# Split fp32r products for three of four SSM input units, the frame table behind the lambda table, and the SSM steps moved in TensorE's order

## The edit

Three of the four input units use the split: ScalarE rounds the unit and the two rows of hT into fp32r, VectorE takes the remainders of both (`split_u`), and TensorE does three matmuls for each product. The three units move behind more query units (places 5, 8, 11). The frame table is built in a loop of its own behind the lambda table, and only then comes head 0 on VectorE. The spread of C goes behind head 0. On TensorE the two lambda turns, the drive, the own drive and the readout move forward. The rounded parts lie in the space of nine later units, which are therefore loaded later.

```diff
-U_UNIT = [0, 3, 6, 9]
-Q_UNIT = [1, 2, 4, 5, 7, 8, 10, 11]
+U_UNIT = [0, 5, 8, 11]
+Q_UNIT = [1, 2, 3, 4, 6, 7, 9, 10]
...
+uh_hi = sb("uh_hi", [P, KT - 2, SEQ], F32R, offset=at["free"])
+uh_lo = sb("uh_lo", [P, KT - 2, SEQ], F32R, offset=at["free"] + 12288)
+uw_hi = sb("uw_hi", [P, 2, 1024], F32R, offset=at["free"] + 24576)
+raw_lo = sb("raw_lo", [P, RING, 1024], F32R, offset=at["raw"])
...
-            if u in range(U_SLOT, U_SLOT + L_BBD):
-                load_unit(U_LATE + u - U_SLOT)
-            if u == K_UNIT[3]:
+            if u == 10:
+                load_unit(U_LATE)
+            if u in range(19, 23):
+                for n in range(2):
+                    load_unit(U_LATE + 1 + 2 * (u - 19) + n)
+            if u == K_UNIT[3] + 1:
...
+        def split_uh(i):
+            k = slice(2 * i - 2, 2 * i)
+            hT_ready(act, 2 * i + 1)
+            nc.scalar.activation(uh_hi[:, k, OWN:], hT[:, 2 * i:2 * i + 2, 0:SEQ - OWN], COPY)
+            nc.scalar.activation(uh_hi[:, k, 0:OWN], hT[:, 2 * i:2 * i + 2, SEQ - OWN:], COPY).then_inc(uh_hi_done, 1)
+        def split_uw(i):
+            landed(act, U_UNIT[i])
...
+            nc.scalar.activation(uw_hi[:, i % 2, :], raw[:, U_UNIT[i] % RING, :], COPY).then_inc(uw_hi_done, 1)
...
-                act.wait_ge(lam_built, 1)
+                act.wait_ge(frame_built, 1)
...
+        def split_u(i):
+            k = slice(2 * i - 2, 2 * i)
+            dve.wait_ge(uh_hi_done, i)
+            TT(uh_lo[:, k, OWN:], hT[:, 2 * i:2 * i + 2, 0:SEQ - OWN], uh_hi[:, k, OWN:].bitcast(F32), ALU.subtract)
+            TT(uh_lo[:, k, 0:OWN], hT[:, 2 * i:2 * i + 2, SEQ - OWN:], uh_hi[:, k, 0:OWN].bitcast(F32), ALU.subtract).then_inc(uh_lo_done, 1)
+            dve.wait_ge(uw_hi_done, i)
+            slot = U_UNIT[i] % RING
+            TT(raw_lo[:, slot, :], raw[:, slot, :], uw_hi[:, i % 2, :].bitcast(F32), ALU.subtract).then_inc(uw_lo_done, 1)
+
+        split_u(1)
         dve.wait_ge(frow_mm, 1)
...
         for l in range(WIN.bit_length() - 1):
+            if l == 0:
+                split_u(2)
+            elif l == 4:
+                split_u(3)
             grow_tables(l)
...
+        for l in range(OWN.bit_length() - 1):
+            grow_frame(l)
+        nc.vector.sem_inc(frame_built, 1)
         pre(0)
         post(0)
+        for ri in range(2):
+            for g2 in range(2):
...
+                TS(cbd[rows, ri, :, c], c_nat[rows, ri, :, :], (1.0, -1.0)[ri], None, ALU.mult).then_inc(c_spread, 1)
...
         for h in range(1, N_HEADS - 1):
+            if h == 1:
+                read_drive()
             pre(h)
             post(h)
             if h == 1:
-                read_drive()
                 sum_windows()
...
         def u_unit(u):
+            i = U_UNIT.index(u)
+            if i:
+                pe.wait_ge(uw_lo_done, i)
+                pe.wait_ge(uh_lo_done, i)
+                for t in range(TOK):
+                    for k in range(2):
+                        rows, c = (slice(None), 2 * i - 2 + k, slice(P * t, P * t + P)), slice(512 * k, 512 * k + 512)
+                        mm = mm3(ps[:, B_SSM + t, :], uh_hi[rows], uh_lo[rows], uw_hi[:, i % 2, c], raw_lo[:, u % RING, c],
+                                 False, i == 3 and k == 1)
+                mm.then_inc(unit_used, 1)
+                return
...
             elif h == 1:
-                turn_lam(1)
-            elif h == 6:
+                drive()
+            elif h == 2:
+                own_drive()
+            elif h == 5:
                 readout()
             own_unit(K_UNIT[h] + 1, h_own_rows, None)
+            if h == 0:
+                turn_lam(0)
             if h == N_HEADS - 1:
                 scores(h)
             own_unit(K_UNIT[h] + 2, h_own_rows, None)
-            if h == 0:
-                turn_lam(0)
-            elif h == 1:
-                drive()
-            elif h == 2:
-                own_drive()
             if h < N_HEADS - 1:
                 scores(h)
+            if h == 0:
+                turn_lam(1)
```

More of the change, by code:

```diff
@@ L186, in build @@
     xh_p = [xh[:, 2 * (j % 2):2 * (j % 2) + 2, 512 * (j // 2):512 * (j // 2) + 512] for j in range(4)]
-    late = (free_p + bbd_p + tmp_p + xhi_p + bbT_p + bb_p + decay_p + raw_p[0:2] + e1_p + raw_p[2:3] + lam_p + cbd_p + raw_p[3:]
+    late = (free_p + bbd_p + tmp_p + xhi_p + bbT_p + bb_p + decay_p + e1_p + raw_p[0:2] + lam_p + cbd_p + raw_p[2:]
             + qd_p + pk_p + bias_p + xh_p + whi_p + zt_p)
     LATE = len(late)
-    L_BBD, L_TMP, L_XHI, L_BBT, L_BB, L_DECAY, L_E1, L_LAM, L_CBD = 9, 10, 11, 13, 14, 15, 18, 21, 25
-    L_RAW = (16, 17, 20, 26, 27, 28, 29, 30)
+    L_BBD, L_TMP, L_XHI, L_BBT, L_BB, L_DECAY, L_E1, L_LAM, L_CBD = 9, 10, 11, 13, 14, 15, 16, 20, 24
+    L_RAW = (18, 19, 25, 26, 27, 28, 29, 30)
     L_QD, L_BIAS, L_XH, L_WHI, L_ZT = 31, 33, 34, 38, 40
-    LATE_ORDER = [*range(L_XH), *range(8), *range(L_XH, L_ZT), *range(8, 16), *range(L_ZT, LATE)]
+    FREE = [8, *range(8)]
+    LATE_ORDER = [*FREE, *range(L_BBD, L_XH), *FREE[:8], *range(L_XH, L_ZT), FREE[8], *range(L_BBD, 16), *range(L_ZT, LATE)]
     while len(LATE_ORDER) < N_UNITS - U_LATE:
         LATE_ORDER.append(LATE_ORDER[len(LATE_ORDER) - LATE])
+    uh_hi = sb("uh_hi", [P, KT - 2, SEQ], F32R, offset=at["free"])
+    uh_lo = sb("uh_lo", [P, KT - 2, SEQ], F32R, offset=at["free"] + 12288)
+    uw_hi = sb("uw_hi", [P, 2, 1024], F32R, offset=at["free"] + 24576)
+    raw_lo = sb("raw_lo", [P, RING, 1024], F32R, offset=at["raw"])
     junk = sb("junk", [P, 1024], offset=at["wT"])
@@ L201, in build @@
     bt = sb("bt", [P, 4, PAIRS, SSM_GROUP], offset=at["u_sb"] + 4096)
-    c_nat = sb("c_nat", [P, 2, PAIRS, SSM_GROUP], offset=at["u_own"])
+    c_nat = sb("c_nat", [P, 2, PAIRS, SSM_GROUP], offset=at["ga"])
     junk2 = sb("junk2", [P, 1024], offset=at["wT"] + 4096)
@@ L250, in build @@
     u_copied = sem("u_copied"); u_zeroed = sem("u_zeroed"); tables_seeded = sem("tables_seeded"); spread_zeroed = sem("spread_zeroed")
-    bb_done = sem("bb_done"); bb_spread = sem("bb_spread"); c_spread = sem("c_spread"); lam_built = sem("lam_built")
+    uh_hi_done = sem("uh_hi_done"); uw_hi_done = sem("uw_hi_done"); uh_lo_done = sem("uh_lo_done"); uw_lo_done = sem("uw_lo_done")
+    bb_done = sem("bb_done"); bb_spread = sem("bb_spread"); c_spread = sem("c_spread"); lam_built = sem("lam_built"); frame_built = sem("frame_built")
     decay_set = sem("decay_set")
@@ L371, in load_unit @@
                 sp.wait_ge(unit_used, U_LATE + last + 1)
+            elif place < 8:
+                sp.wait_ge(unit_used, U_UNIT[-1] + 1)
             elif place == L_BBD:
@@ L435, in _ @@
                 load_bias((u - K_UNIT[3]) // 3 + 2)
-            if u in range(U_SLOT, U_SLOT + L_BBD):
-                load_unit(U_LATE + u - U_SLOT)
-            if u == K_UNIT[3]:
+            if u == 10:
[4 more added lines that the diff above has]
+            if u == K_UNIT[3] + 1:
                 load_unit(U_LATE + L_BBD)
                 load_unit(U_LATE + L_TMP)
-            if u == K_UNIT[4] + 1:
+            if u == K_UNIT[4]:
                 for n in range(L_XHI, L_BBT):
                     load_unit(U_LATE + n)
-            if u == K_UNIT[5] + 1:
+            if u == K_UNIT[5]:
                 load_unit(U_LATE + L_BBT)
-            if u == K_UNIT[6]:
+            if u == K_UNIT[5] + 2:
                 load_unit(U_LATE + L_BB)
-            if u == K_UNIT[7]:
+            if u == K_UNIT[6] + 2:
                 load_unit(U_LATE + L_DECAY)
@@ L546, in _ @@
         nc.scalar.activation(prm[:, 17, :], prm[:, 2, :], ACT.Exp).then_inc(prep_act, 1)
+        def split_uh(i):
[5 more added lines that the diff above has]
+            landed(act, U_UNIT[i])
+            if i > 2:
+                act.wait_ge(unit_used, U_UNIT[i - 2] + 1)
+            nc.scalar.activation(uw_hi[:, i % 2, :], raw[:, U_UNIT[i] % RING, :], COPY).then_inc(uw_hi_done, 1)
+        split_uh(1)
         act.wait_ge(args_ready, 1)
@@ L576, in drain_gate @@
             half = slice(256 * (n % 2), 256 * (n % 2) + 256)
+            if n == 0:
+                act.wait_ge(c_spread, 4)
             nc.scalar.activation((ga, gs)[n // 2][:, half], ps[:, g % 2, 0:256], ACT.Tanh, scale=0.5).then_inc(drained_act, 1)
@@ L620, in copy_u @@
             act.wait_ge(bb_done, 2)
-            act.wait_ge(c_spread, 4)
             nc.scalar.activation(u_own[:, :], ps[0:OWN, B_SSM, :], COPY).then_inc(u_copied, 1)
@@ L657, in _ @@
                 act.wait_ge(prep_act, 2)
+                split_uw(1)
                 set_decay()
+            if u == 3:
+                split_uh(2)
+                split_uw(2)
             if u == 8:
@@ L663, in _ @@
                 nc.scalar.activation(nlam[:, 2:4], nlam[:, 0:2], ACT.Exp).then_inc(prep_act, 1)
+                split_uh(3)
+                split_uw(3)
             if u == U_UNIT[-1] + 1:
@@ L676, in _ @@
                     copy_uT()
-                if h == 1:
```

(30 more changed lines are left out.)

## The computation

```python
h = rmsnorm(x, g_mix[layer])
proj = h @ w_in[layer]
q, k, v, u, gate_a, gate_s = jnp.split(proj, SPLITS, axis=-1)
attn = diff_attention(q, k, v, rel_bias, lam, subln_g[layer], lam_init)
y = s5_ssm(u, ...)          # s[t] = lam_b * s[t-1] + B u[t];  y = Re(C s) + d u
z = jax.nn.gelu(y) @ w_glu[layer]
...
mixed = jax.nn.sigmoid(gate_a) * attn + jax.nn.sigmoid(gate_s) * ssm
x = x + mixed @ w_out[layer]
h = rmsnorm(x, g_mlp[layer])
x = x + jnp.square(jax.nn.relu(h @ w1[layer])) @ w2[layer]
```

## Where the time went without the edit

| what | value |
|---|---|
| time, median of 3 | 266.39 us (266.26 to 266.62) |
| profiled execution | 268.79 us |
| its span on the slowest core | 267.0 us (263.9 to 267.0) |
| TensorE matmul busy | 258.9 us, 97% |
| VectorE busy | 120.0 us, 45% |
| ScalarE, GpSimd busy | 62.0 us, 31.2 us |
| granted TensorE clock, slowest core | 0.989 |
| VectorE idle before head 0's maximum | 3.44 us, for the scores |
| VectorE, one operation of 128x1024 floats (lambda table, last step) | 1.22 us |
| spread of C into `cbd` on VectorE (L884) | 1.24 us, from 27.65 us |
| readout on TensorE (L1396) starts | 134.97 us |

### Profiler output for the unedited kernel

The page is one execution under the profiler, slowest core; times in us unless marked ns, Lnnn a source line. Parts: engine busy times, 40 slices in busy tenths (PEclk is TensorE's granted clock), DMA queues, the critical chain, the costliest instruction groups (busy, mean ns, idle before and its releaser), DMA issues.

```text
span 267.0 us, 4213 instructions; the slowest of 8 cores (263.9 to 267.0 us)
## 1 busy us (share of the span) xinstructions
PE 258.9 (97%) x1636; PEld 148.8 (56%) x1636; DVE 120.0 (45%) x310; ACT 62.0 (23%) x131; POOL 31.2 (12%) x39
## 2 busy tenths in 40 slices
PE   7999999999999999999999999999899999999992
PEld 7954344447485655455465567788636556533330
DVE  0667999994104989889553231111212211210002
ACT  2473021226141113131182233211311011000002
POOL 7000000030101011317151001410000000000000
PEclk9999999999999999999999889999999999999999
DMA  5799999489999998878769979962999999999961
GB/s 144 228 261 276 240 307 344 119 277 303 325 322 297 271 339 251 240 205 248 251 212 327 339 250 304 330 232 56 300 311 330 347 336 348 347 299 321 317 199 39
DMA packets 22603, 72.02 MB, mean 270 GB/s; under 512 B 3096, under 2 KB 3352, under 8 KB 22584
## 3 DMA queue, kind: packets, MB, share of 16 engines
q1 hardware_dynamic: 21952, 70.94, 84.2%
q10 hardware_dynamic: 632, 0.82, 1.3%
HBM read 70.83 MB, written 0.92 MB: 269 GB/s over the span
## 4 chain that ended last, share of the span: by engine, by line
PE 91%; DMA 5%; ACT 1%; DVE 0%; issue 0%; SPq 0%
PE ps L1278 23%; PE ps L1309 21%; PE ps L1449 13%; PE ps L1253 8%; DMA xh<-x 3%; PE ps L1322 3%; PE ps L1221 3%; PE ps L1223 3%; PE ps L1222 3%; PE ps L1334 3%; PE ps L1256 3%; PE ps L1432 2%; DMA raw<-units 2%; PE ps L1287 1%; PE ps L1371 1%; PE ps L1359 1%
## 5 line engine op out<-in xcount | busy, mean ns | idle before, releaser
L1309 PE MATMUL ps<-hT,raw 128*128 128x512 f32 x128 | 56.5, 594 | 0.0
L1309 PEld LDWEIGHTS ps<-hT,raw 128*128 128x128 f32 x128 | 24.2, 190 | 30.5 <-issue 30.5
L489 POOL TENSOR_TENSOR bias<-bias,mask 128x512 f32<-128x512 f32 x8 | 13.5, 1690 | 114.3 <-DMA bias<-frow_dram 114.3
L1278 PE MATMUL ps<-raw,hT 128*64 128x256 f32 x192 | 24.0, 391 | 0.0
L1253 PE MATMUL ps<-raw,hT 128*128 128x512 f32 x48 | 21.7, 601 | 0.0
L1278 PEld LDWEIGHTS ps<-raw,hT 128*64 128x64 f32 x192 | 12.7, 138 | 8.7 <-issue 3.0
L1253 PEld LDWEIGHTS ps<-raw,hT 128*128 128x128 f32 x48 | 8.8, 190 | 12.8 <-issue 12.0
L502 POOL TENSOR_TENSOR xh_lo<-xh,xh_hi 128x512 fp32r<-128x512 f32 x8 | 12.6, 1582 | 28.4 <-ACT xh_hi L610 28.4
L1228 PE MATMUL ps<-ident 128*128 128x128 f32 x82 | 12.8, 321 | 1.8 <-POOL ident L476 1.8
L899 DVE CUSTOM_DVE_ANT_0 Pm<-ps,bias 128x512 f32<-128x512 f32 x8 | 5.5, 690 | 19.2 <-PE ps L1322 19.2
L1198 DVE SCALAR_TENSOR_TENSOR fr<-ps,x_rs 128x256 f32<-128x256 f32 x8 | 3.4, 425 | 23.8 <-PE ps L1287 23.8
(11 more groups left out here) (304 smaller groups left out, 402.2 us busy)
## 6 DMA issues: line engine op xcount, KB each, us to landing
raw<-units SPq DMA_DIRECT2D x36, 512.0 KB, 9.2
late_free<-units SPq DMA_DIRECT2D x26, 512.0 KB, 12.8
late_raw<-units SPq DMA_DIRECT2D x16, 512.0 KB, 11.8
late_lam<-units SPq DMA_DIRECT2D x8, 512.0 KB, 11.5
xh<-units SPq DMA_DIRECT2D x6, 512.0 KB, 6.6
xh<-x SPq DMA_DIRECT2D x4, 512.0 KB, 8.4
bias<-frow_dram SPq DMA_DIRECT2D x32, 64.0 KB, 4.1
late_xhi<-units SPq DMA_DIRECT2D x4, 512.0 KB, 11.4
```

Of the source, the lines that this page charges most:

```text
L489: nc.gpsimd.tensor_tensor(bias[:, h % 2, :], bias[:, h % 2, :], mask[:, :], ALU.add).then_inc(bias_masked, 1)
L1278: mm = MM(ps[OWN * e:OWN * e + OWN, group_bank(g), 0:256].rearrange("p (n v) -> p n v", v=P), rows[:, k, :], columns[:, :, e, :], start=(i ...
L1309: mm = MM(ps[:, B_K, :], raw_of(u)[:, k // 4, c], hT[:, k, :], start=(k == 0), stop=(k == KT - 1))
```

## On the chip

The kernel now needs 4.1% more time.

The changed kernel takes 278.9 us (median of 4, 275.9 to 292.2) against 266.5 us, a ratio of 1.041 with an interval from 1.031 to 1.052. The ratios here, and the times given for the experiments, leave out executions that a low clock on a whole die had lengthened, as the one of 292.2 us; the median of 278.9 contains it.

A forecast was written before the change was run, and what follows sets the result against it. TensorE was taken to bound the kernel from 16 us on. Sum: 266.4 - 4.86 (split) + 3.1 (head 0's wait) + 4.7 (readout's wait) = 269.3, with 0.3 for small lambda-turn waits 269.6 us, range 266.6 to 272.0.

The forecast's parts named there:

- the clock's term in the sum: TensorE behind the two waits: lost clock could add to the time; named without a size and not summed.
- The split units without a wait of TensorE: Z stage: split matmuls follow each other 0.23 us apart; remainders charged to VectorE, no TensorE wait before these units summed.
- Saving by the split: Three input units on TensorE: 5.45 us each for the split matmuls instead of 7.07, saving 4.86 us.
- A wait of about 3.1 us before head 0's turn: TensorE, there at 70.5 us, waits about 3.1 us for VectorE's combine matrix, estimated at 73.6 us.
- A wait of about 4.7 us before the readout: Readout behind the turn ending at 124.4 us; last state product ends at 129.1, so TensorE waits about 4.7 us.
- The strongest way to the other side: First wait closes, faster last three state products leave 1.5 us of the second: about 263.4 us; no separate chance given.

## Looking back

### Why the direction was right and the time too low

The main cause: the new order makes TensorE wait for VectorE twice, 3.05 us before the turn of head 0 (the frame table now comes ahead of head 0 on VectorE) and 4.75 us before the readout (placed one head earlier, before VectorE has its states), on the slowest core, and with each wait TensorE falls to a low clock, which costs 4.8 us more there. With VectorE's old order around heads 0 and 1, the old place of the readout and the old place of head 7's bias load, and all else of the change kept, the kernel went from 1.041 to 1.0032 of the time before. The forecast was 269.6 us; the time was 278.9.

The step that failed is the clock's term in the sum: the forecast named lost clock behind the waits and put it at nothing, and it came to 4.8 us on the slowest core. A second term at nothing, TensorE's waits before the split units, came to 1.9 us. The waits themselves were forecast, which is why the direction was right.

- *"Lost clock behind the waits could add to it."* This was named and left out of the sum. It measured 3.0 us at the turn and the drive and 1.8 at the readout and the gate units on the slowest core, where the granted clock was 0.67 and 0.69 over ten and eleven microseconds. With the same waits filled by transposes it was 1.00 on all cores, and the ratio fell from 1.041 to 1.029. The Trainium skill, page "TensorE: Matmul & The Clock Gate", section "What's actually happening", says that the clock is gated to half, 1.2 instead of 2.4 GHz, by how busy the array has been; the rows behind the two waits agree, with 1.97 us for a turn that takes 1.00 at full clock.
- *The split units without a wait of TensorE.* This step failed too: the forecast charged the remainders to VectorE alone. A split unit must be landed, rounded (1.06 us on ScalarE) and subtracted (1.23 us on VectorE) before its first matmul, and TensorE was there earlier. The three waits come to 1.9 us on the slowest core, and from 0.3 to 3.5 on the others. Where they were the main thing left of the change, they took up to 3.8 us of the 4.1 saved, which is why the slowest core does not gain from the split with the old order.
- *Saving by the split, forecast 4.86 us from 5.45 us a unit.* A little high: a split unit takes 5.70 us, from its first matmul to what follows, so three save 4.1.
- *A wait of about 3.1 us before head 0's turn.* Its size came right: 3.0 to 4.0 us by core, 3.05 on the slowest, and with the readout and the bias load put back still 3.1 to 4.0. The two times that it was taken from did not: on the slowest core VectorE had the combine matrix at 77.4 us instead of 73.6, and TensorE was free at 74.4 instead of 70.5. Both were late by nearly the same, and that the difference came out at 3.05 is in part luck. VectorE's three remainders with their waits took 10.1 us instead of 8; the rest of its delay was not taken apart.
- *A wait of about 4.7 us before the readout.* Right on the slowest core, 4.75; 2.6 to 3.7 on the others. The spread is VectorE's last products, which take 2.28 us instead of 1.22 while GpSimd adds and subtracts between SBUF tensors: three of them do so on core 5, two on cores 0, 4 and 6, where the wait is 3.68, and one on the other four, where it is 2.61, in steps of 1.07 us. The Trainium skill, page "SBUF — State Buffer", section "Who interferes with whom", says that a VectorE instruction with two SBUF inputs contends with a GpSimd instruction that reads SBUF, through a shared pair of ports that one of them locks; these rows agree, with 1.07 us added to an operation.
- *The strongest way to the other side: the first wait closes and the second shrinks to 1.5 us, 263.4 us in all.* It did not come: on no core did the first wait close, and the second was never under 2.6 us.
- *What the forecast did not see at all.* Behind both waits stand others. With head 0 ahead of the frame alone, head 1's turn waited 2.0 to 2.9 us, since VectorE reads the drive (7.0 us) before head 1; with the readout put back alone, head 7's turn waited, since its bias load now stands behind loads that wait for the readout. Each edit alone left 1.036 and 1.039, and the two together 1.035.

The sum of the slowest core's terms, -4.1 (split) + 1.9 (split units' waits) + 0.3 (first key unit's wait) + 0.7 (lambda turns) + 3.05 + 3.0 (head 0's wait and the slow stretch behind it) + 4.75 + 1.8 (the readout's) = 11.4 us, stands against the 11.8 by which that core's span grew. The forecast's sum was 3.2 us; of the 8.2 between the two, 4.8 are the clock, 1.9 the split units' waits, and the rest the smaller saving and the small waits. What the remaining 0.3% of the split with the old order consists of was not taken apart further than its waits.

### What to carry to other kernels

When one engine is nearly always busy, moving a step forward on it gains nothing by itself: compare where the step would stand with where its producer ends before moving it. In the trace of the kernel before, the turn behind which the readout was to stand ended at 124.4 us, and VectorE's last state product at 129.1. Price a new wait of TensorE with the slow stretch behind it, here 3.0 us on top of 3.05 and 1.8 on top of 4.75. And when undoing a suspected cost does not bring the time back, look for the next wait in line before dropping the cause: here four edits had to come together (head 0 ahead of the frame, the drive read behind head 1, the readout, and the bias load), the last of them an index in a list of load places.

### What was not expected

- Waits of equal length do not always bring a low clock: before the readout, cores 1, 2, 3 and 7 of the changed kernel each waited 2.6 us, and from 129 to 140 us the granted clock was 0.84 on core 1 and 1.00 on the other three. Around head 0's turn it fell on all eight, to between 0.66 and 0.90 over 77 to 87 us. A wait of 2.0 us can be followed by it as well: with head 0 ahead of the frame, head 1's turn waited 1.98 us on core 3, and from 87 to 97 us the granted clock there was 0.66.
- The clock also fell without a wait, and to another value: in the kernel before, cores 6 and 7 were granted 0.81 in every 2 us from 146 to 160 us, where TensorE was busy throughout (10.00 of 10.00 us from 150 on) in glu units and a turn, while the other six had 1.00. Behind the waits above it was 0.50. What brought the 0.81 stays open. In the profiled execution core 6 is the slowest of the kernel before, at 267.0 us against 264.4 on core 5, so the 9.2 us by which the slowest span grew are less than the 11.8 on core 5.
